# Later scores in a threaded attention, and another order of loads around a projection

## The chip, the cores and the metric

The kernel runs on one core of a Trainium2 chip. The metric is the device time in microseconds (us) of one execution, as the median of several runs. TensorE (PE) multiplies, VectorE (DVE) and ScalarE (ACT) do element work, GpSimd (POOL) small work, and SyncE (SP) issues nearly all DMA transfers, in the order of its own program.

## The reference

One decoder layer on 512 prompt rows and 8 x 8 sample rows (T = 576 rows, width 1024), float32. What matters here:

```python
h = _rmsnorm(x, g_attn[l])
z = h @ w_in                          # q, k, v, u, s, memory query, three gates
a = softmax(q1 k1 + bias) - lam * softmax(q2 k2 + bias)     # prompt: causal, 8 heads
o_da = _rmsnorm(a @ v, subln_g) * (1.0 - lam_init)          # samples: 512 paged keys + 8 new
o_mx = softmax(q_mem k_mem) @ v_mem                         # 4 heads, 256 memory tokens
merged = gate0 * (o_da @ wb0) + gate1 * (o_sg @ wb1) + gate2 * (o_mx @ wb2)
x = x + merged @ w_out                # then SwiGLU FFN and final norm
```

## The kernel before

Every dense product goes by panels. A panel is 128 output columns: 1024 x 128 weights (512 KB), streamed into one of two slots `w_raw`, split by ACT into a high part (`split_hi`, L694, which waits until the panel that used the slot is multiplied) and by DVE into a low part (`split_lo`, L1167), and multiplied by PE (L1869) as eight groups (k = 0 to 7) of six matmuls of 288 columns. The accumulator of a panel is evacuated by ACT or DVE; `acc_free` counts that. The load of panel p (`load_w`, L506) waits until the low part of panel p - 2 is made. Panels are numbered from `FIRST[stage]`. The stages that follow each other here are u, da_gate (8 panels), sg_branch (16), zm (8), da_proj (8), mx_branch (16).

**Prompt attention** is threaded between the groups of the da_gate panels and the first two of sg_branch: behind group q PE runs `p_step(q)`. There are 32 tiles (8 heads x 4 query blocks, in the order 0, 2, 1, 3 of `TILE_ORDER`, so 1, 3, 2, 4 key blocks of 128 wide). For tile n: PE writes two score maps (L2024, 64 rows of the array each) into banks 4 and 5; DVE adds the bias (`p_logits`, L1382, two instructions and a minimum each); ACT takes two exponentials (L842); DVE makes a reciprocal (L1392), a ratio (L1394) and the combination a = p1 + ratio * p2 (`p_combine`, L1400); PE transposes it (`p_turn_probs`, L2034); ACT copies it out (L851); PE multiplies with the values (`p_values`, L2043). Every eight steps the output of a head is turned (`p_turn_out`, L2015) and copied by ACT (L871). On DVE the order is logits(n+1), combine(n), [norm, split_lo]; so logits(n+2) stand ahead of combine(n+1).

**Samples.** In the 24 panels from sg_branch on, each half panel is a unit g. Sample b has its score at unit S_UNIT[b] - 1, its exponentials at S_UNIT[b], turn of the probabilities one later, values two, combination three, and the turn of its output five later. SP writes its order of loads by hand as a sorted list of (unit, kind, number): "w" weights, "k" keys and "v" values of a sample (four pages of 512 KB each; two key slots, one value slot).

**da_proj and the memory attention.** ACT and DVE split the attention output (`o_split`; DVE's part counts in `o_lo_done`), then eight panels follow. For panel n ACT does `split_hi` of panel n + 2; DVE does `split_lo` of panel n + 2, then multiplies the accumulator with the gate of panel n (L1510, this raises `acc_free`), then adds (L1513). So the low part of panel mx_branch+1 stands ahead of the last evacuation of da_proj, and that ahead of the first maximum of the memory attention (L1525). The gate `load_gate(n)` (L629, 288 KB) waits for the evacuation of panel n - 2. Memory keys and values of a sample are 1 MB each (`mem_keys` L633, `mem_values` L638, two slots each); those of samples 0 and 1 are loaded during da_proj, the others go out as slots come free. `kmT` and `vm_nat` (L656, L657, 1 MB each) are the memory keys and values of the prompt.

Of the kernel before, what the change touches and what calls it, by code (L numbers as in the profile page):

```python
# [30 lines left out]
KT = D // P  # L31
SEQ = 512
NB, TS = 8, 8
# [9 lines left out]
HEADS, DK, DV = 8, 64, 128  # L43
# [16 lines left out]
FIRST = {}  # L60
# [24 lines left out]
TILES_P = HEADS * QT  # L85
P_STEP = 2 * TILES_P + 1


S_UNIT = (2, 7, 13, 18, 24, 29, 35, 40)
S_UNITS = 2 * 24  # L90


# [5 lines left out]
def decoder_layer(nc, xT, memT, w_stream, page_table, cache_k, cache_v, mem_k, mem_v, consts,  # L98
# [3 lines left out]
    with ctx:  # L102
# [140 lines left out]
        def bank(n):  # L243
            return acc[n // 2][:, n % 2, :] if n < 4 else ps4[:, n - 4, :]
# [61 lines left out]
        def sem(name):  # L306
            return ctx.enter_context(nc.semaphore(name))
# [71 lines left out]
        o_lo_done = sem("o_lo_done")  # L379
# [15 lines left out]
        s_scores = sem("s_scores")  # L395
# [28 lines left out]
        p_oss = sem("p_oss")  # L424
# [44 lines left out]
        def wait(eng, s, value):  # L469

            if not isinstance(value, int) or value > 0:
                eng.wait_ge(s, value)
# [30 lines left out]
        def _(sp):  # L503
            def load_w(p, u, off=0):
                wait(sp, w_lo_done, p - 1)
                sp.dma_start(w_raw[:, u, :], w_stream[bass.ds(p + off, 1)].rearrange("a p n -> (a p) n"))\  # L506
                    .then_inc(w_loaded[u], 16)
# [19 lines left out]
            def key_pages(b):  # L527
                e, at_k = b % 2, page_of(b)
                for j in range(PAGES):
                    sp.dma_start(k_slot[e][:, :, j * PAGE:(j + 1) * PAGE],  # L530
                                 cache_k[bass.ds(at_k[j], 1)].rearrange("a p (h n) -> (a p) h n", h=HEADS))\
                        .then_inc(k_loaded[e], 16)

            def value_pages(b):
                at_v = page_of(b)
                for j in range(PAGES):
                    sp.dma_start(v_pg[:, j, :], cache_v[bass.ds(at_v[j], 1)].rearrange("a p n -> (a p) n"))\
                        .then_inc(v_loaded, 16)
                sp.dma_start(v_new[0:TS, :], vs_out[b * TS:(b + 1) * TS, :]).then_inc(v_new_loaded, 16)
# [67 lines left out]
            sp.wait_ge(p_pv, TILES_P)  # L607
            sp.wait_ge(v_zero, 1)
            value_pages(0)
            orders = [(2 * c - 2.5, "w", c) for c in range(2, 24)]  # L610
            orders += [(S_UNIT[b] - 6 if b > 1 else 2.5, "k", b) for b in range(1, NB)]
            orders += [(S_UNIT[b] - 3, "v", b) for b in range(1, NB)]
            for at_unit, kind, n in sorted(orders):
                if kind == "w":
                    load_w(FIRST["sg_branch"] + 2 + n, n % 2)
                elif kind == "k":
                    if n == 1:
                        sp.wait_ge(p_oss, HEADS)
                    else:
                        sp.wait_ge(s_scores, n - 1)  # L620
                    key_pages(n)
                else:
                    sp.wait_ge(s_pv, n)
                    value_pages(n)

            def load_gate(n):
                if n >= 2:
                    sp.wait_ge(acc_free[n % 2], FIRST["da_proj"] // 2 + n // 2)
                sp.dma_start(g_slot[n % 2][:, :], gate_d[n]).then_inc(gate_loaded[n % 2], 16)  # L629

            def mem_keys(b, e):
                wait(sp, m_scores, b - 1)
                sp.dma_start(km_pg[:, e], mem_k[bass.ds(b, 1)].rearrange("a p (f m) -> (a p) f m", f=KT))\  # L633
                    .then_inc(km_loaded[e], 16)

            def mem_values(b, e):
                wait(sp, m_pv, b - 1)
                sp.dma_start(vm_pg[:, e], mem_v[bass.ds(b, 1)].rearrange("a (m p) n -> (a p) m n", p=P))\  # L638
                    .then_inc(vm_loaded[e], 16)

            for n in range(2):
                load_w(FIRST["da_proj"] + 2 + n, n)
            sp.wait_ge(gate_stored, 16 * KT)
            sp.wait_ge(s_oout, NB)
            load_gate(0)
            load_gate(1)
            for n in range(2, KT):
                load_w(FIRST["da_proj"] + 2 + n, n % 2)
                load_gate(n)
                if n % 2 == 0 and n < 6:  # L650
                    mem_keys(n // 2 - 1, n // 2 - 1)
                elif n < 6:
                    mem_values(n // 2 - 1, n // 2 - 1)
            sp.wait_ge(early_stored, 48)
            sp.wait_ge(o_lo_done, 2 * KT)
            sp.dma_start(kmT[:, :, :], mkT_out.rearrange("(k p) n -> p k n", p=P)).then_inc(kv_loaded, 16)  # L656
            sp.dma_start(vm_nat[:, :, :], mv_out.rearrange("(m p) n -> p m n", p=P)).then_inc(kv_loaded, 16)  # L657

            mem_keys(2, 0)
            with sp.Fori(1, NB // 2 - 1) as i:  # L660
# [29 lines left out]
        def _(act):  # L690
# [208 lines left out]
            def s_out_all(b):  # L899
                act.wait_ge(s_pv, b + 1)  # L900
                wait(act, s_comb, b)
                nc.scalar.activation(o_all[:, :], bank(7)[:, 0:2 * DV], ACT.Copy).then_inc(s_oall, 1)

            def s_square(b):
                act.wait_ge(s_comb, b + 1)
                nc.scalar.activation(s_junk[:, :], bank(7)[0:64, 2 * DV:3 * DV], ACT.Square,
                                     accum_out=col(S_SS, 64)).then_inc(s_oss, 1)
# [22 lines left out]
            for g in range(S_UNITS):  # L930
                if g - 2 in S_UNIT:
                    s_out_all(S_UNIT.index(g - 2))
                if g - 3 in S_UNIT:
                    s_square(S_UNIT.index(g - 3))
                if g % 2:
# [922 lines left out]
        def _(pe):  # L1858
# [152 lines left out]
            def p_turn_out(h):  # L2011
                pe.wait_ge(p_onorm, h + 1)
                pe.wait_ge(p_aT, min(QT * h + 7, TILES_P))
                for i in range(QT):
                    last = nc.tensor.transpose(bank(6)[:, i * P:(i + 1) * P], o_p[:, h % 2, i * DV:(i + 1) * DV], ident)  # L2015
                last.then_inc(p_oT, 1)

            def p_score(n):
                h, i = n // QT, TILE_ORDER[n % QT]
                w = (i + 1) * P  # L2020
                wait(pe, p_logit, n)
                for c in range(2):
                    rows = slice(c * DK, (c + 1) * DK)
                    last = nc.tensor.matmul(bank(4 + c)[:, 0:w], qT[rows, h, i * P:(i + 1) * P],  # L2024
                                            kT[rows, h, 0:w], start=True, stop=True)
                last.then_inc(p_scores, 1)

            def p_turn_probs(n):
                m, i = n % 2, TILE_ORDER[n % QT]
                pe.wait_ge(p_a, n + 1)  # L2030
                wait(pe, p_aT, n)
                wait(pe, p_oout, len([h for h in range(HEADS) if 8 * h + 16 < 2 * n + 3]))
                for j in range(i + 1):
                    last = nc.tensor.transpose(bank(6)[:, j * P:(j + 1) * P], a_p[:, m, j * P:(j + 1) * P], ident)  # L2034
                last.then_inc(p_turn, 1)

            def p_values(n):
                m, h, i = n % 2, n // QT, TILE_ORDER[n % QT]
                pe.wait_ge(p_aT, n + 1)
                if n % QT == 0:  # L2040
                    wait(pe, p_copied, h)
                for j in range(i + 1):
                    last = nc.tensor.matmul(bank(7)[:, i * DV:(i + 1) * DV], aT_p[:, m, j * P:(j + 1) * P],  # L2043
                                            v_nat[:, j, h * DV:(h + 1) * DV], start=j == 0, stop=j == i)
                last.then_inc(p_pv, 1)

            def p_step(q):

                n = (q - 3) // 2
                if q % 2 == 0 and q // 2 + 1 < TILES_P:  # L2050
                    p_score(q // 2 + 1)
                if q % 2 and 0 <= n < TILES_P:
                    p_turn_probs(n)
                if q % 2 and 0 < n <= TILES_P:
                    p_values(n - 1)
                if q % 8 == 0 and 0 <= q // 8 - 2 < HEADS:
                    p_turn_out(q // 8 - 2)

            p_score(0)
            for c in range(KT):  # L2060
                slot_free("da_gate", c // 2, c % 2)
                panel(FIRST["da_gate"] + c, c % 2, h_hi, h_lo, behind=lambda k: p_step(8 * c + k))
# [67 lines left out]
            def zone_step(c, k):  # L2130
                if c < 2:
                    p_step(8 * (KT + c) + k)
                if k == KT // 2 - 1:
                    sample_step(2 * c)
                elif k == KT - 1:
                    sample_step(2 * c + 1)
# [317 lines left out]
```

## Time and profile before

| | |
|---|---|
| median of 3 runs | 1401.35 us (1396.88 to 1402.23) |
| the profiled execution's own time | 1401.35 us |
| its span in the profile | 1399.5 us |
| PE busy | 1325.4 us, 95% |
| DVE busy | 667.9 us, 48% |
| ACT busy | 523.7 us, 37% |
| DMA | 178.96 MB, mean 128 GB/s |

The busy share is that of the whole span. In a timeline the columns are the start in us, the duration, engine and line, the operation with what it writes and reads, its shape and count, and in brackets the idle time ahead of it with what ended it. Matmuls overlap: the distance between starts is what counts, not the duration.

### The profile page before, as it was taken

The numbers are of one execution on the slowest core, as the hardware profiler recorded it, in microseconds if no ns is written. First come the engines' busy times: TensorE is split into PE (matmuls) and PEld (weight loads), VectorE is DVE, ScalarE is ACT, GpSimd is POOL, SyncE is SP. The second block draws the span as 40 slices with busy tenths as digits, with TensorE's granted clock in tenths as the row PEclk, the third lists the DMA queues.
The fourth block names the chain that finished last, engine by engine and source line by source line (L and its number), as shares of the span: only waits on it lengthen the run. The fifth ranks groups of instructions, "written<-read, shape, count | busy, mean of one in ns | idle before, by whom it ended". The sixth has DMA issues, their size and how long they took to land.

```text
span 1399.5 us, 25871 instructions
## 1 busy us (share of the span) xinstructions
PE 1325.4 (95%) x9982; PEld 1242.8 (89%) x9982; DVE 667.9 (48%) x1172; ACT 523.7 (37%) x1009; POOL 52.1 (4%) x106
## 2 busy tenths in 40 slices
PE   5889999999899999999897899999899999999995
PEld 4789999999788888888895579999899999999995
DVE  5353232233466532222333333447888888863334
ACT  5342322123367622222312342235555555552220
POOL 1020000000001010100000000000000000000000
PEclk9899999999999999999999999999899999999997
DMA  5355221624122196867267602222122222212221
GB/s 200 109 179 171 93 98 61 199 102 143 58 81 75 60 297 207 282 203 247 78 238 274 268 20 86 75 90 90 61 104 106 90 90 90 90 61 91 90 90 67
DMA packets 82078, 178.96 MB, mean 128 GB/s; under 512 B 5869, under 2 KB 40941, under 8 KB 80982
## 3 DMA queue, kind: packets, MB, share of 16 engines
q1 hardware_dynamic: 80246, 170.90, 35.5%
q0 software_dynamic: 1760, 7.08, 1.4%
q8 instruction: 49, 0.80, 0.2%
q14 instruction: 23, 0.19, 0.0%
HBM read 166.13 MB, written 14.18 MB: 129 GB/s over the span
## 4 chain that ended last, share of the span: by engine, by line
PE 61%; issue 30%; DVE 4%; DMA 2%; ACT 2%; POOL 0%; SPq 0%; POOLq 0%; DVEq 0%; ACTq 0%
PE acc L1869 49%; PE ps L2024 2%; DMA vm_pg<-mem_v 2%; PE ps L2097 1%; PE ps L2043 1%; PE ps L2074 1%; DVE w_lo L1167 1%; PE acc L2239 1%; ACT w_hi L694 1%; PE ps L2034 1%; DMA b_sel<-bias_select 1%; PE ps L1896 1%; PE ps L1989 1%; PE acc L2219 1%; PE acc L2191 0%
## 5 line engine op out<-in xcount | busy, mean ns | idle before, releaser
L1167 DVE TENSOR_TENSOR w_lo<-w_raw,w_hi 128x1024 fp32r<-128x1024 f32 x144 | 176.8, 1229 | 414.8 <-ACT w_hi L694 414.0
L1869 PE MATMUL acc<-h_hi,w_hi 128*128 128x288 f32 x1152 | 259.5, 307 | 1.8 <-issue 0.8
L1869 PE MATMUL acc<-h_lo,w_hi 128*128 128x288 f32 x1152 | 248.3, 297 | 0.0
L1869 PE MATMUL acc<-h_hi,w_lo 128*128 128x288 f32 x1152 | 248.2, 297 | 0.0
L694 ACT ACTIVATE w_hi<-w_raw 128x1024 fp32r<-128x1024 f32 x144 | 151.6, 1054 | 188.7 <-PE acc L1869 108.2
L1869 PEld LDWEIGHTS acc<-h_hi,w_hi 128*128 128x128 f32 x1152 | 182.9, 189 | 19.5 <-issue 15.7
L1869 PEld LDWEIGHTS acc<-h_lo,w_hi 128*128 128x128 f32 x1152 | 185.5, 189 | 0.0
L1869 PEld LDWEIGHTS acc<-h_hi,w_lo 128*128 128x128 f32 x1152 | 185.4, 189 | 0.0
L2293 PE MATMUL acc<-xs_hi,w_hi 128*128 128x288 f32 x352 | 105.6, 300 | 5.3 <-DVE w_lo L1591 4.2
L2293 PE MATMUL acc<-xs_lo,w_hi 128*128 128x288 f32 x352 | 105.6, 300 | 0.0
L2293 PE MATMUL acc<-xs_hi,w_lo 128*128 128x288 f32 x352 | 105.6, 300 | 0.0
L2293 PE MATMUL acc<-xs_hi,w_lo_b 128*128 128x288 f32 x264 | 78.1, 296 | 0.0
L2293 PE MATMUL acc<-xs_lo,w_hi_b 128*128 128x288 f32 x264 | 77.9, 295 | 0.0
L2293 PE MATMUL acc<-xs_hi,w_hi_b 128*128 128x288 f32 x264 | 77.6, 294 | 0.0
L2320 PE MATMUL acc<-g_lo,w_hi 128*128 128x288 f32 x352 | 76.5, 299 | 0.0
L1869 PE MATMUL acc<-m_hi,w_hi 128*128 128x256 f32 (+1 forms) x256 | 67.9, 306 | 8.2 <-DVE w_lo L1167 3.4
L2293 PEld LDWEIGHTS acc<-xs_hi,w_hi 128*128 128x128 f32 x352 | 67.6, 192 | 5.7 <-DVE w_lo L1591 4.4
L2293 PEld LDWEIGHTS acc<-xs_lo,w_hi 128*128 128x128 f32 x352 | 67.6, 192 | 0.0
L2293 PEld LDWEIGHTS acc<-xs_hi,w_lo 128*128 128x128 f32 x352 | 67.4, 191 | 0.0
L1869 PE MATMUL acc<-m_hi,w_lo 128*128 128x256 f32 (+1 forms) x256 | 65.8, 298 | 0.0
L1869 PE MATMUL acc<-m_lo,w_hi 128*128 128x256 f32 (+1 forms) x256 | 65.8, 298 | 0.0
L2320 PE MATMUL acc<-g_hi_main,w_hi 128*128 128x288 f32 x304 | 65.7, 297 | 0.0
(317 smaller groups left out, 2365.2 us busy)
## 6 DMA issues: line engine op xcount, KB each, us to landing
w_raw<-w_stream SPq DMA_DIRECT2D x166, 512.0 KB, 3.3
v_pg<-cache_v SPq DMA_DIRECT2D x32, 512.0 KB, 5.3
w_raw_b<-w_stream SPq DMA_DIRECT2D x22, 512.0 KB, 3.9
k_even<-cache_k SPq DMA_DIRECT2D x16, 512.0 KB, 6.2
k_odd<-cache_k SPq DMA_DIRECT2D x16, 512.0 KB, 6.6
km_pg<-mem_k SPq DMA_DIRECT2D x8, 1024.0 KB, 7.0
vm_pg<-mem_v SPq DMA_DIRECT2D x8, 1024.0 KB, 7.9
x_sb<-xT SPq DMA_DIRECT2D x8, 576.0 KB, 9.3
```

Of the source, the lines that this page charges most:

```text
L694: nc.scalar.activation(w_hi[:, u, :], w_raw[:, u, :], ACT.Copy).then_inc(w_hi_done, 1)
L1167: nc.vector.tensor_tensor(w_lo[:, u, :], w_raw[:, u, :], w_hi[:, u, :].bitcast(F32), ALU.subtract)\
L1869: last = nc.tensor.matmul(acc[a][:, c, 0:n], w[:, u, k * P:(k + 1) * P], x[:, k0 + k, c * n:(c + 1) * n], start=start and k == 0 and t == ...
L1896: last = nc.tensor.transpose(bank(4 + u)[:, j * P:(j + 1) * P], turn[:, u, j * P:(j + 1) * P], ident)
L1989: nc.tensor.matmul(bank(4 + u)[:, j * P:(j + 1) * P], s_nat[:, j, n * P:(n + 1) * P], sg_w[:, n, :], start=True, stop=True)
L2024: last = nc.tensor.matmul(bank(4 + c)[:, 0:w], qT[rows, h, i * P:(i + 1) * P], kT[rows, h, 0:w], start=True, stop=True)
L2034: last = nc.tensor.transpose(bank(6)[:, j * P:(j + 1) * P], a_p[:, m, j * P:(j + 1) * P], ident)
L2043: last = nc.tensor.matmul(bank(7)[:, i * DV:(i + 1) * DV], aT_p[:, m, j * P:(j + 1) * P], v_nat[:, j, h * DV:(h + 1) * DV], start=j == 0, ...
L2074: last = nc.tensor.matmul(bank(4 + c)[rows, 0:HK], q_blk[:, h, :], k_slot[e][:, h, c * HK:(c + 1) * HK], start=lane == 0, stop=lane == 1)
L2097: last = nc.tensor.matmul(bank(7)[rows, 0:256], pT_s[:, j * P + 32 * g:j * P + 32 * g + 32], v, start=j == 0, stop=j == PAGES)
L2293: last = nc.tensor.matmul(pair_bank(j, s), w[:, k * P:(k + 1) * P], x[:, k, X_KIND[j], :], start=BANK_START[j] and k == 0 and t == 0, stop ...
L2320: last = nc.tensor.matmul(acc[a][:, c, 0:HT], w[:, u, k * P:(k + 1) * P], x[:, c * HT:(c + 1) * HT], start=start and k == 0 and t == 0, st ...
```

## The change

Three edits: the score of tile n+2 moves from step 2n+2 to step 2n+3, behind turn and values; five samples move by one unit, and the loads around them are sorted otherwise; and SP issues the loads of the da_proj stage in another order.

```diff
-S_UNIT = (2, 7, 13, 18, 24, 29, 35, 40)
+S_UNIT = (2, 7, 13, 19, 24, 30, 36, 41)
@@ SP
             value_pages(0)
-            orders = [(2 * c - 2.5, "w", c) for c in range(2, 24)]
-            orders += [(S_UNIT[b] - 6 if b > 1 else 2.5, "k", b) for b in range(1, NB)]
+            sp.wait_ge(p_oss, HEADS)
+            key_pages(1)
+            orders = [(2 * c - 1, "w", c) for c in range(2, 24)]
+            orders += [(S_UNIT[b] - 6 if b > 2 else S_UNIT[0], "k", b) for b in range(2, NB)]
             orders += [(S_UNIT[b] - 3, "v", b) for b in range(1, NB)]
...
-                    if n == 1:
-                        sp.wait_ge(p_oss, HEADS)
-                    else:
-                        sp.wait_ge(s_scores, n - 1)
+                    sp.wait_ge(s_scores, n - 1)
                     key_pages(n)
...
-            for n in range(2):
-                load_w(FIRST["da_proj"] + 2 + n, n)
             sp.wait_ge(gate_stored, 16 * KT)
             sp.wait_ge(s_oout, NB)
             load_gate(0)
             load_gate(1)
-            for n in range(2, KT):
-                load_w(FIRST["da_proj"] + 2 + n, n % 2)
-                load_gate(n)
-                if n % 2 == 0 and n < 6:
-                    mem_keys(n // 2 - 1, n // 2 - 1)
-                elif n < 6:
-                    mem_values(n // 2 - 1, n // 2 - 1)
+            sp.wait_ge(o_lo_done, 2 * KT)
+            for e in range(2):
+                load_w(FIRST["da_proj"] + 2 + 2 * e, 0)
+                load_gate(2 + 2 * e)
+                load_w(FIRST["da_proj"] + 3 + 2 * e, 1)
+                load_gate(3 + 2 * e)
+                mem_keys(e, e)
+                mem_values(e, e)
+            load_w(FIRST["da_proj"] + 6, 0)
+            load_gate(6)
+            load_w(FIRST["da_proj"] + 7, 1)
+            load_gate(7)
             sp.wait_ge(early_stored, 48)
-            sp.wait_ge(o_lo_done, 2 * KT)
             sp.dma_start(kmT[:, :, :], mkT_out.rearrange("(k p) n -> p k n", p=P)).then_inc(kv_loaded, 16)
             sp.dma_start(vm_nat[:, :, :], mv_out.rearrange("(m p) n -> p m n", p=P)).then_inc(kv_loaded, 16)
+            stream(FIRST["da_proj"] + 8, FIRST["mx_branch"] + 2)
@@ PE
             def p_step(q):
                 n = (q - 3) // 2
-                if q % 2 == 0 and q // 2 + 1 < TILES_P:
-                    p_score(q // 2 + 1)
+                if q == 1:
+                    p_score(1)
                 if q % 2 and 0 <= n < TILES_P:
                     p_turn_probs(n)
                 if q % 2 and 0 < n <= TILES_P:
                     p_values(n - 1)
+                if q % 2 and 0 <= n < TILES_P - 2:
+                    p_score(n + 2)
                 if q % 8 == 0 and 0 <= q // 8 - 2 < HEADS:
                     p_turn_out(q // 8 - 2)
```

## Rows read from the trace of the kernel before

**Rows 1.** The page: busy time of PE, DVE, ACT; the weight loads.
```profile
PE 1325.4 (95%) x9982; PEld 1242.8 (89%) x9982; DVE 667.9 (48%) x1172; ACT 523.7 (37%) x1009; POOL 52.1 (4%) x106
...
w_raw<-w_stream SPq DMA_DIRECT2D x166, 512.0 KB, 3.3
```
**Rows 2.** Timeline of PE in the da_gate stage: groups and what stands between.
```profile
410.06 0.52 PE L1869 MATMUL acc<-h_hi,w_hi 128*128 128x288 f32 x2
...
411.04 0.49 PE L2024 MATMUL ps<-kT,qT 64*128 64x128 f32 x4
411.46 0.54 PE L1869 MATMUL acc<-h_hi,w_hi 128*128 128x288 f32 x2
...
412.37 0.38 PE L2034 MATMUL ps<-cst,a_p 128*128 128x128 f32 x2
...
415.00 0.66 PE L2015 MATMUL ps<-cst,scaled 128*128 128x128 f32 x4
...
416.53 0.63 PE L2034 MATMUL ps<-cst,a_p 128*128 128x128 f32 x4
```
**Rows 3.** Timeline of DVE, same stage: first logits and combine of three tiles.
```profile
374.00 0.56 DVE L1382 CUSTOM_DVE_ANT_0 logit_p<-ps,square 128x384 f32<-128x384 f32 x1 [1.75 <-PE ps L2024]
...
375.46 0.35 DVE L1400 SCALAR_TENSOR_TENSOR a_p<-logit_p,small 128x128 f32<-128x128 f32 x1
378.24 0.42 DVE L1382 CUSTOM_DVE_ANT_0 logit_p<-ps,square 128x256 f32<-128x256 f32 x1 [2.43 <-PE ps L2024]
...
379.44 0.62 DVE L1400 SCALAR_TENSOR_TENSOR a_p<-logit_p,small 128x384 f32<-128x384 f32 x1
381.20 0.69 DVE L1382 CUSTOM_DVE_ANT_0 logit_p<-ps,square 128x512 f32<-128x512 f32 x1 [1.15 <-PE ps L2024]
...
382.93 0.48 DVE L1400 SCALAR_TENSOR_TENSOR a_p<-logit_p,small 128x256 f32<-128x256 f32 x1
```
**Rows 4.** Timeline of PE at the start of the da_gate stage.
```profile
372.30 1.65 PE L2024 MATMUL ps<-kT,qT 64*128 64x384 f32 x4 [4.34 <-DVE small L1382]
373.88 0.85 PE L1869 MATMUL acc<-h_hi,w_hi 128*128 128x288 f32 x2
```
**Rows 5.** Timelines of SP, ACT and DVE in the da_proj stage.
```profile
705.64 0.32 SPq L629 DMA_DIRECT2D gate<-gate_d  x1
...
715.43 1.06 ACT L694 ACTIVATE w_hi<-w_raw 128x1024 fp32r<-128x1024 f32 x1 [5.34 <-PE acc L1869]
...
717.66 0.75 DVE L1510 SCALAR_TENSOR_TENSOR scaled<-gate,acc 128x576 f32<-128x576 f32 x1
...
721.83 1.06 ACT L694 ACTIVATE w_hi<-w_raw 128x1024 fp32r<-128x1024 f32 x1 [5.34 <-PE acc L1869]
...
751.12 0.42 DVE L1525 TENSOR_REDUCE small<-ps 128x1 f32<-128x256 f32 x1
```
**Rows 6.** Timeline of SP: issue of page, weight and memory loads.
```profile
498.28 5.67 SPq L530 DMA_DIRECT2D k_odd<-cache_k  x4
...
652.55 1.91 SPq L537 DMA_DIRECT2D v_pg<-cache_v  x4
...
655.05 31.20 SPq L506 DMA_DIRECT2D w_raw<-w_stream  x5
...
738.06 0.38 SPq L656 DMA_DIRECT2D kmT<-mkT_out  x1
738.48 0.58 SPq L657 DMA_DIRECT2D vm_nat<-mv_out  x1
```
**Rows 7.** DMA issues at 655.05, 738.06 and 738.48: KB, us to landing.
```profile
w_raw<-w_stream SPq DMA_DIRECT2D x1, 512.0 KB, 7.5
...
kmT<-mkT_out SPq DMA_DIRECT2D x1, 1024.0 KB, 8.5
vm_nat<-mv_out SPq DMA_DIRECT2D x1, 1024.0 KB, 10.6
```
**Rows 8.** Timeline of PE at the end of panel 3 of sg_branch.
```profile
519.88 0.27 PE L2112 MATMUL ps<-cst,o_s 64*128 64x64 f32 x1
```

## Prediction

> **What bounds the kernel now.** I read the page first: the matmul engine is busy 95% of the span [rows 1], so time is lost or won only where that engine (PE) waits or where its order of work changes. The reader should then go to three stages of the trace. First the stage of the eight da_gate panels (from 372 us on), where prompt attention is threaded between groups of six matmuls; the timeline of PE shows what each threaded piece costs [rows 2], and that of VectorE (DVE) shows the chain from a tile's scores to the probabilities that PE turns [rows 3]. PE never waits there, apart from the start [rows 4]. Second the 24 panels from sg_branch on, with the samples; PE shows no wait there either. Third the eight da_proj panels, 6.40 us each (715.43 to 721.83), and the memory attention behind them [rows 5], with the transfers, their issue and the times that they take [rows 6, 7].
>
> **Part 1, p_step.** Step q is one group of six matmuls plus what is threaded behind it. Before, the score of tile n+2 stands at step 2n+2, and turn(n) and values(n-1) at 2n+3. After, all three stand at 2n+3, score last. Nothing is added or removed; 30 scores move a step later.
> What PE saves: from the group that follows values to the score is 0.98 us (410.06 to 411.04), from the group that follows a score to the turn 0.91 us (411.46 to 412.37) [rows 2]. A bare group is 0.80 us, an eighth of a 6.40 us panel [rows 5]. So two groups cost 1.89 us before; after, they are neighbours, 0.91 + 0.80 = 1.71 us, and 0.18 us less is spent. But the score now stands directly behind values, and that passage is not in the trace: 0 at least, 0.18 at most; I take the middle, 0.09.
> What it may cost: on DVE, logits(n+2) stand ahead of combine(n+1), and turn(n+1) waits for that combine. Before, score(n+2) had three groups and turn(n), values(n-1) between itself and turn(n+1). Now it has two groups, 1.71 us. The chain is: DVE starts 0.12 us after the score has ended (373.88 to 374.00) [rows 3, 4]; logits, reciprocal, ratio and combine take 374.00 to 375.81 = 1.81 us (three blocks of logits, one of combine), 378.24 to 380.06 = 1.82 us (two and three), 381.20 to 383.41 = 2.21 us (four and two) [rows 3]; and PE starts after DVE, which I price at the same 0.12 us (0 at least). That is 2.05, 2.06 and 2.45 us, all above 1.71: each becomes a wait of PE. For the fourth kind (one block of logits, four of combine) the chain is shorter, six block lengths against seven, but its window also holds the turn of a head's output and ScalarE's copy of it, 415.00 to 416.53 = 1.53 us [rows 2]. Before: 0.98 + 1.53 = 2.51; after: 0.91 + 1.53 = 2.44.
> Against the old windows: +0.16, +0.17, +0.56 and -0.07 us for 7, 8, 8 and 7 tiles: 1.1 + 1.4 + 4.5 - 0.5 = 6.5 us. With 30 x 0.09 = 2.7 us: 9.2 us. At the start, score(1) waits 4.34 us for the first logits [rows 4]; it now stands behind one group more, which fills 0.80 us of that wait. Sum: **+8.4 us**. Bounds: passage and return lag at nothing, 6.5 - 23 x 0.12 - 0.8 = 2.9; passage at 0.18 and no gain at the start, 6.5 + 5.4 = 11.9.
> PE's own cost at such passages is where a rule bears: the Trainium skill ("TensorEngine Tiling (Array Packing)", section Key Properties) says that a change of the tiling mode drains the engine. The score works on 64 rows and everything around it on 128, so the number of such changes stays the same, which speaks against a gain; by that rule the passage would cost nearly its upper bound, and the sum would be +11 us instead of +8.4.
>
> **Part 2, S_UNIT and the orders.** Five samples move by one unit (half a panel); work is unchanged. Distances of six put the score of one sample and the output turn of the last into one step; there are four such pairs instead of three. One passage less, at most 0.18 us; I count 0. The keys of sample 1 and 2 now go out ahead of the weights of panel sg_branch+4: eight transfers of 512 KB. Those of sample 1 go out from 498.28 now [rows 6], and those of sample 2 right behind. At 2.5 us per 1 MB (below) 4 MB are 10 us, the weights 1.25 more, 2.0 to start: landed at about 511.6, split by 513.9. Panel 4 begins right behind the output turn of sample 0, at 519.88 to 520.15 [rows 8]. About 6 us to spare: 0. Were it gone, each us late is one us of PE. The other loads keep two units or more: a value load waits for the values of the sample before and has five half panels.
>
> **Part 3, the order of transfers in da_proj.** Before, SP sends per panel: weights (two panels ahead), gate, one 1 MB transfer of memory keys or values. A panel is 6.40 us; the split of its weights starts as soon as the panel two before is done. After: weights of panels 2 and 3 wait for the o_da split; then per pair of panels: weights, gate, weights, gate, keys, values. Two things follow. A gate load waits for the evacuation of the panel two before it (acc_free), and that stands on DVE behind the split of the panel's weights sent just before: weights landed, then split_hi, split_lo and evacuation, 715.43 to 718.41 = 3.0 us [rows 5], then the gate, then the next weights. And the weights of panels 4 and 6 now stand behind a gate and 2 MB.
> Landing times: weights alone 3.3 us [rows 1]. The second MB of kmT and vm_nat lands 738.48 + 10.6 - 738.06 - 8.5 = 2.5 us after the first [rows 6, 7], so 0.5 MB are 1.25 us and a start is about 2.0 us. A gate (288 KB, 0.7 us) and weights issued 0.35 us after it: 0.35 + 0.7 + 3.3 = 4.35 us. Gate, keys, values, weights (2.9 MB): 6.9 + 2.0 = 8.9 us at least; weights behind four value pages landed 655.05 + 7.5 - 652.55 = 10.0 us after the first of 2.6 MB [rows 6, 7], which scales to 11.0; I take 9.7. Last gate, kmT, vm_nat and two weights: 0.4 + 0.4 + 10.6 + 2.5, less 1.25 for the weights that stood ahead before: 12.7 at least, 15 at most, I take 13.2.
> The path: gate 2 goes out at 705.64 as before [rows 5]; weights 3 at 706.0, landed 710.0; panel 1 evacuated 713.0. Weights 4 land at 713.0 + 9.7 = 722.7; evacuation 725.7, against 721.83 when panel 4 could begin [rows 5]: PE waits 3.9 us. Weights 5: 725.7 + 4.35 = 730.05, evacuation 733.05. Weights 6: 742.75, evacuation 745.75, against panel 5's end at 733.05 + 6.40 = 739.45: a second wait, of 6.3 us. Weights 7: 750.1, evacuation 753.1. Then the loads of mx_branch+0 and +1 stand behind kmT and vm_nat: 753.1 + 13.2 = 766.3. These two count, because ScalarE and DVE split mx_branch+1 and evacuate panel 7 ahead of the first maximum of the memory attention. That maximum comes at 751.12, 3.7 us after panel 7 has ended at 747.43 [rows 5] (721.83 + 4 x 6.40). After: 766.3 + 3.7 = 770.0. **+18.9 us**, and everything behind it moves along, since the loads of keys and values that bound the memory attention go out after the first scores and values there. Bounds: the two bulk terms at 8.9 and 11.0, the rest at theirs: 18.9 - 2 x 0.8 - 0.5 = +16.8 and 18.9 + 2 x 1.3 + 1.8 = +23.3. PE itself begins panel 7 at 753.1 and ends it at 759.5, before the weights land, so the path at the end runs over DMA, ScalarE and DVE.
> What hid these loads before: weights 4 went out just ahead of gate 2, so at about 705.3, landed some 3.3 us later, and were split at 715.43, 6.8 us after that. The new order delays them by 14.
> The path rests on transfers of one queue being served in order. The row behind four value pages shows it: 7.5 us, against 3.3 for weights alone [rows 1, 7]. The Trainium skill ("DMA: Bandwidth & Descriptors", section Queues, rings and completion order) says that each DMA engine consumes the descriptors of a ring in order. By that rule the sum is the one above; if transfers shared the engines instead, it would be that of the second rival.
>
> **Sum.** 8.4 + 0 + 18.9 = +27.3 us. The profiled execution took 1401.35 us (span 1399.5), which is also the median of the three runs: 1429.
>
> **Rivals.**
> (a) PE does not wait for DVE in part 1, because I have missed slack there. Then -0.18 x 30 + 2.7 - 0.8 = -3.5 us, with part 3: +15.4, 1417. For it: no wait is seen before. Against it: three chains measured above the 1.71 us.
> (b) Weights are not held up behind bulk: say 3.6 us from issue, a little over the 3.3 of a weight load in general. Then weights 4 land at 718.1 (issued 714.5), 5 at 725.5, 6 at 733.5, 7 at 741, and the gate waits still stretch a pair of panels from 12.8 to about 15 us; panel 7 ends 3.4 us late. Sum +11.8, 1413. Against it: the 7.5 us.
> (c) Not slower: the mechanism of (b), at part 1's lower bound of 2.9: +6.3, 1408, within what can be told apart. It decides when weights land less than 4 us after issue with 2 MB ahead and the chain of DVE costs under 3.6 us in all.
> (d) The bulk of part 3 is slower than I take it, at the upper bounds: 23.3 + 11.9, 1437.
>
> **How the numbers follow.** Forecast 0.60, (a) 0.13, (b) 0.10, (c) 0.07, (d) 0.07, and 0.03 for a gain that I don't see. Range 1412 to 1438: from just under (b) to (d). About 0.5% (7 us) is what a measurement can tell from no change: faster 0.03, same 0.07, slower 0.90.
>
> **What would show it.** Part 1: PE waits of 0.3 to 0.7 us at turns (L2034), released by DVE's combine (L1400); a head takes 1.2 us longer than before. Part 2: no wait of PE from 495 to 690. Part 3: two waits of PE, at panels 4 and 6, released by DVE; weights landing 8 us or more after issue; the first maximum of the memory attention (L1525) some 65 us after the issue of gate 2, against 751.12 - 705.64 = 45.5 before [rows 5]. Wrong would be: a stretch that stays at 45.5, which refutes part 3; heads as short as before, which refute part 1.

## The result, and the profile after

The changed kernel takes 1438.45 us (median of four runs, 1437.15 to 1443.91) where the kernel before took 1401.69 (four runs, 1396.88 to 1402.23): ratio 1.0277 (95% interval 1.0243 to 1.0312; ratios here are worked out from all runs, so they differ a little from the quotient of the two medians). It is slower, as forecast, but by 37 us where 27 were forecast: just outside the range of 1412 to 1438. The profiled execution took 1437.26 us, with a span of 1435.4 against 1399.5. Lines up to the edits in p_step stand two numbers further down after than before (L1869 is L1871, L2024 is L2026, L2034 is L2036).

The page of the kernel after: busy time of each engine, then the splits of the weights on ACT (busy, mean ns of one | idle time before them, and what ended it).
```profile
PE 1332.8 (93%) x9982; PEld 1245.0 (87%) x9982; DVE 666.9 (46%) x1172; ACT 524.8 (37%) x1009; POOL 49.9 (3%) x106
...
L696 ACT ACTIVATE w_hi<-w_raw 128x1024 fp32r<-128x1024 f32 x144 | 151.7, 1054 | 225.3 <-DMA w_raw<-w_stream 84.3
```
The instruction counts are those of [rows 1]; PE is busy 7.4 us more (part of that is a lower granted clock, below), and the other 28.5 us of the longer span are idle time.

Where the time went is read from three stages, cut at the same instructions in both traces: from the first waiting score of the da_gate stage to the issue of sample 0's value pages, from there to the split of o_da, and from there to the first maximum of the memory attention (L1525). The stages grow from 120.11 to 129.81, from 198.92 to 207.88 and from 59.79 to 79.10 us: **+9.7, +9.0 and +19.3**, where the prediction had +8.4, 0 and +18.9. The rest of the span is unchanged (648.4 and 648.1), and the start, ahead of any edit, was 1.8 us shorter in this execution: 9.7 + 9.0 + 19.3 - 1.8 - 0.3 = 35.9, the difference of the spans.

Two of these differences are about 1 us too small, because of the clock. Stages 1 and 3 each begin at a wait of PE that both kernels have, and PE runs at the lower granted clock behind it, for a longer or a shorter time. In the first 5.82 us of stage 1 (from 372.30 and from 370.52) the mean granted clock was 0.51 before and 0.72 after; in 9 us from the start of da_proj (693.50 and 710.38) it was 0.70 and 0.81. The unedited stage 1 shows both cases: 120.1 to 120.5 us in the seven executions with the longer stretch, 119.0 to 119.1 in the three with the shorter one; the unedited stage 3 likewise, 59.8 to 60.1 in six and 58.9 in three. The kernel after had the shorter stretch twice. Like against like, part 1 cost some **+10.7** (129.81 - 119.06) and part 3 **+20.2** (79.10 - 58.93).

PE's waits of the kernel after, from 380 to 488 us and then from 490 to 705 (engine, line, what it waited for: us in total, times, longest). Before, the first window had none, and the second only the 3.7 us at the start of da_proj (the wait for `o_da_lo`, L1481), which the kernel after has as well, behind 705. The last row of the second window still belongs to stage 1. The rows list only the waits for a_p of about 0.5 us; the shorter ones of the other tiles show in the distances of starts.
```profile
PE ps L2036 <- DVE a_p L1402: 3.7, 7, 0.5
```
```profile
PE ps L2089 <- ACT square L898: 3.6, 1, 3.6
PE ps L2116 <- DVE o_s L1450: 2.6, 2, 2.2
PE ps L2036 <- DVE a_p L1402: 0.5, 1, 0.5
```
In the whole span, two more are new (before, the wait for p_mb was 4.0 us and none was for scaled):
```profile
PE acc L1871 <- DVE scaled L1512: 10.2, 3, 5.0
...
PE ps L2186 <- ACT p_mb L979: 9.8, 1, 9.8
```

**Stage 1**, timeline of PE after, two steps of one head (start, us; in brackets the wait and its releaser):
```profile
424.40 1.13 PE L2026 MATMUL ps<-kT,qT 64*128 64x512 f32 x4
425.46 0.54 PE L1871 MATMUL acc<-h_hi,w_hi 128*128 128x288 f32 x2
...
427.85 0.44 PE L2036 MATMUL ps<-cst,a_p 128*128 128x128 f32 x2 [0.52 <-DVE a_p L1402]
428.13 0.83 PE L2045 MATMUL ps<-v_nat,aT_p 128*128 128x128 f32 x6
428.89 0.49 PE L2026 MATMUL ps<-kT,qT 64*128 64x128 f32 x4
```
and of DVE in the same stretch:
```profile
425.57 0.69 DVE L1384 CUSTOM_DVE_ANT_0 logit_p<-ps,rms_b 128x512 f32<-128x512 f32 x1 [1.93 <-PE ps L2026]
...
427.31 0.48 DVE L1402 SCALAR_TENSOR_TENSOR a_p<-logit_p,small 128x256 f32<-128x256 f32 x1
```
Two groups stand between a score and the turn (425.46 to 427.85 = 2.39 us). DVE begins 0.11 us after the score has ended and needs 2.2 us up to the combine's end; PE turns as soon as that is done. A head takes 15.60 us now (six heads, 393.19 to 486.81) and took 14.13 (393.51 to 478.27).

**Stage 2**, timeline of SP after (issue of a load; the second number is the time that the issue took):
```profile
505.35 6.46 SPq L530 DMA_DIRECT2D k_odd<-cache_k  x4
514.62 4.52 SPq L530 DMA_DIRECT2D k_even<-cache_k  x4
519.18 1.58 SPq L506 DMA_DIRECT2D w_raw<-w_stream  x1
523.18 1.90 SPq L537 DMA_DIRECT2D v_pg<-cache_v  x4
525.12 0.37 SPq L539 DMA_DIRECT2D v_new<-vs_out  x1
525.54 0.56 SPq L506 DMA_DIRECT2D w_raw<-w_stream  x1
```
the DMA issue of 525.54 (KB each, us to landing), which is near the 7.5 us of the weights behind four value pages in [rows 7]:
```profile
w_raw<-w_stream SPq DMA_DIRECT2D x1, 512.0 KB, 7.9
```
and ACT, with PE behind it:
```profile
533.52 1.06 ACT L696 ACTIVATE w_hi<-w_raw 128x1024 fp32r<-128x1024 f32 x1 [6.86 <-DMA w_raw<-w_stream]
...
534.68 0.72 ACT L898 ACTIVATE square<-square,small 128x520 f32<-128x520 f32 x1
...
535.54 1.12 PE L2089 MATMUL ps<-cst,square 128*128 128x128 f32 x4 [3.64 <-ACT square L898]
```
PE does not wait for these weights, which its next panel needs later. It waits for the exponentials of a sample, which stand behind the split of the weights in ACT's program, and so does the copy of the last sample's output (L914, 534.48), for which this turn waits too. Behind the wait PE also ran slower (window, us, busy time and instructions of PE, PEld, DVE, ACT, POOL; then granted clock, DMA share, GB/s):
```profile
531.50:535.50 4.00, 0.40 (x4) 0.16 (x2) 0.89 (x1) 1.97 (x4) 0.00 (x0) 0.84 0.41 166
535.50:541.50 6.00, 5.96 (x27) 5.88 (x28) 1.63 (x5) 0.00 (x0) 0.00 (x0) 0.54 0.29 90
```
A granted clock of 0.54 is nearly the lower level (1.2 of 2.4 GHz). Pairs of matmuls start 0.48 us apart there and 0.27 us apart otherwise. Nine such pairs (536.5 to 541.0) cost 9 x 0.21 = 1.9 us, with the turn some 2.4. Waits of 6.2 us and these 2.4 make up 8.6 of the stage's 9.0.

**Stage 3**, timeline of SP after, between the first late gate and the last loads:
```profile
721.66 0.32 SPq L628 DMA_DIRECT2D gate<-gate_d  x1
...
728.97 0.32 SPq L628 DMA_DIRECT2D scaled<-gate_d  x1
729.33 0.43 SPq L632 DMA_DIRECT2D km_pg<-mem_k  x1
729.80 0.44 SPq L637 DMA_DIRECT2D vm_pg<-mem_v  x1
730.29 0.46 SPq L506 DMA_DIRECT2D w_raw<-w_stream  x1
742.53 0.33 SPq L628 DMA_DIRECT2D gate<-gate_d  x1
...
770.96 0.33 SPq L628 DMA_DIRECT2D scaled<-gate_d  x1
```
and the issue of 730.29, then the maximum that ends the stage (DVE):
```profile
w_raw<-w_stream SPq DMA_DIRECT2D x1, 512.0 KB, 9.2
```
```profile
787.31 0.42 DVE L1527 TENSOR_REDUCE small<-ps 128x1 f32<-128x256 f32 x1
```
From gate 2 (721.66) to that maximum are 65.65 us, against 45.5 before [rows 5] and the forecast "some 65". That is 20.2 us more, the like-for-like cost of part 3.

### The profile page after: what moved, and what is told of

It is laid out like the page before. It is cut to its first block, busy times and chain, and to the rows that moved or that the text cites. A ratio compares the mean times of both kernels' runs of the same rounds, so it can differ in the third digit from the quotient of the medians.

```text
span 1435.4 us, 25874 instructions
## 1 busy us (share of the span) xinstructions
PE 1332.8 (93%) x9982; PEld 1245.0 (87%) x9982; DVE 666.9 (46%) x1172; ACT 524.8 (37%) x1009; POOL 49.9 (3%) x106
## 4 chain that ended last, share of the span: by engine, by line
PE 50%; issue 30%; DVE 7%; DMA 6%; ACT 3%; SPq 2%; POOL 0%; POOLq 0%; DVEq 0%; ACTq 0%
PE acc L1871 39%; DMA w_raw<-w_stream 4%; PE ps L2026 2%; DVE logit_p L1384 2%; ACT w_hi L696 2%; DMA vm_pg<-mem_v 2%; DVE w_lo L1169 1%; PE ps L2045 1%; PE ps L2101 1%; PE ps L2036 1%; PE acc L2243 1%; DVE a_p L1402 1%; SPq L530 1%; PE ps L2078 1%; SPq L524 1%
## 5 line engine op out<-in xcount | busy, mean ns | idle before, releaser
L1871 PE MATMUL acc<-h_hi,w_hi 128*128 128x288 f32 x1152 | 257.9, 305 | 1.8 <-issue 0.8
L1871 PE MATMUL acc<-h_lo,w_hi 128*128 128x288 f32 x1152 | 248.6, 297 | 0.0
L1871 PE MATMUL acc<-h_hi,w_lo 128*128 128x288 f32 x1152 | 248.5, 297 | 0.0
L1871 PEld LDWEIGHTS acc<-h_hi,w_hi 128*128 128x128 f32 x1152 | 183.9, 190 | 22.2 <-issue 18.3
L1871 PEld LDWEIGHTS acc<-h_lo,w_hi 128*128 128x128 f32 x1152 | 185.8, 189 | 0.0
L1871 PEld LDWEIGHTS acc<-h_hi,w_lo 128*128 128x128 f32 x1152 | 185.7, 189 | 0.0
L1871 PE MATMUL acc<-m_hi,w_hi 128*128 128x256 f32 (+1 forms) x256 | 66.8, 301 | 7.9 <-DVE w_lo L1169 3.4
L2324 PE MATMUL acc<-g_hi_main,w_lo 128*128 128x288 f32 x304 | 65.4, 296 | 0.0
L1871 PE MATMUL acc<-m_hi,w_lo 128*128 128x256 f32 (+1 forms) x256 | 65.0, 294 | 0.0
```

The source lines that it names most:

```text
L1871: last = nc.tensor.matmul(acc[a][:, c, 0:n], w[:, u, k * P:(k + 1) * P], x[:, k0 + k, c * n:(c + 1) * n], start=start and k == 0 and t == ...
L2324: last = nc.tensor.matmul(acc[a][:, c, 0:HT], w[:, u, k * P:(k + 1) * P], x[:, c * HT:(c + 1) * HT], start=start and k == 0 and t == 0, st ...
```

## Experiments

Each kernel was timed beside the kernel before on the same chip; "stage" is the stretch defined above, of the profiled execution. Where nothing of a stage is edited, it measures 119.0 to 120.5 (stage 1), 198.8 to 198.9 (stage 2) and 58.9 to 60.1 us (stage 3). The scatter of stages 1 and 3 is that of the clock; a stage is compared below with those that had the same stretch of the lower clock, about 120.2 or 119.06 us in stage 1 and 59.9 or 58.9 in stage 3.

**The three parts alone.** e1_scores has only the new p_step:
```
-if q % 2 == 0 and q // 2 + 1 < TILES_P:
-    p_score(q // 2 + 1)
+if q == 1:
+    p_score(1)
 ...
+if q % 2 and 0 <= n < TILES_P - 2:
+    p_score(n + 2)
```


> Part 1 alone (scores moved to the step of turn and values), the rest as before. Theory A: the waits of TensorE for VectorE's combine are what the da_gate stage lost (the first issue of value pages came 9.7 us later, counted from the first wait of that stage): +9 to +10 us. Rival B: the losses belong together (a late attention delays the loads of the samples, which is what part 2 showed): then less than the sum of the parts is found in the single ones, and this alone gives up to +18 us. Rival C: the new passages on TensorE itself cost it, and the waits are hidden: +9 us too, but then with waits of under 0.1 us at the turns.

Measured: 1408.27 against 1399.49 us, ratio 1.0069 (1.0045 to 1.0093); stage 1 took 129.75 (+10.7, with the shorter stretch), and PE waited 4.2 us, 8 times, at turns for a_p. Part 1 costs what it cost in the whole.

e2_samples has only the new S_UNIT and the new orders:
```
-S_UNIT = (2, 7, 13, 18, 24, 29, 35, 40)
+S_UNIT = (2, 7, 13, 19, 24, 30, 36, 41)
 ...
-orders = [(2 * c - 2.5, "w", c) for c in range(2, 24)]
-orders += [(S_UNIT[b] - 6 if b > 1 else 2.5, "k", b) for b in range(1, NB)]
+sp.wait_ge(p_oss, HEADS)
+key_pages(1)
+orders = [(2 * c - 1, "w", c) for c in range(2, 24)]
+orders += [(S_UNIT[b] - 6 if b > 2 else S_UNIT[0], "k", b) for b in range(2, NB)]
 ...
```


> Part 2 alone (S_UNIT and the sorted order of loads in the sample stage). Theory A: loads of weights that go out late make ScalarE wait in split_hi, with the exponentials and the output of a sample behind it in its program, and TensorE waits for those: +9 us, with two waits of TensorE, at the turn of sample 1's probabilities and at the turn of sample 3's output. Rival B: it needs the late start that part 1 gives (the keys of sample 1 go out late): then below +3 us here.

Measured: 1409.94 against 1399.49, ratio 1.0073 (1.0050 to 1.0096); stage 2 took 209.30 (+10.4). Its new waits of PE:
```profile
PE ps L2084 <- ACT square L895: 4.5, 1, 4.5
...
PE ps L2111 <- DVE o_s L1447: 2.4, 1, 2.4
```
The 9.0 us that the prediction had at nothing belong to this part and to no interplay with the others.

e3_projection has only the new order of da_proj's transfers:
```
+for e in range(2):
+    load_w(FIRST["da_proj"] + 2 + 2 * e, 0)
+    load_gate(2 + 2 * e)
+    load_w(FIRST["da_proj"] + 3 + 2 * e, 1)
+    load_gate(3 + 2 * e)
+    mem_keys(e, e)
+    mem_values(e, e)
```


> Part 3 alone (order of loads in the da_proj stage). Theory A (weights behind a gate wait and 2 MB, then the two panels of mx_branch behind 2 MB more): +19 us, as worked out before. Rival B: part of that was the state in which the changed samples left the queue: below +15 us.

Measured: 1421.48 against 1399.49, ratio 1.0152 (1.0117 to 1.0188); stage 3 took 79.76 (+19.9, with the longer stretch). The three ratios add up to 0.69 + 0.73 + 1.52 = 2.9% against 2.8% for the whole: within the intervals the parts are additive.

**Part 1, what makes PE late.** e4_combine_first is e1_scores with DVE's combine of a tile ahead of the logits of the next one:
```
+p_combine(n)
 p_logits(n + 1)
-p_combine(n)
```


> Part 1 alone, and on VectorE combine(n) ahead of logits(n+1) instead of behind them. Theory A (the chain logits(n+2), combine(n+1) is what TensorE waits for): the waits at the turns go; new ones of a few tenths of a us may come at the scores, which now wait for logits that have just begun. -3 to +4 us against before, and at least 5 us faster than part 1 alone. Rival C (the passages on TensorE cost it, not the chain): +9 us, as part 1 alone. Rival D (the wait only moves to the scores): +6 to +12 us, with waits of TensorE at the scores as long as those at the turns were.

Measured: 1399.83 against 1399.49, ratio 0.9993 (0.9974 to 1.0011); stage 1 took 119.61 (against 120.2, with the longer stretch), and PE's waits at turns are gone. Timeline of PE (the same tile as above):
```profile
424.12 0.53 PE L1869 MATMUL acc<-h_hi,w_hi 128*128 128x288 f32 x2
...
425.82 0.38 PE L2034 MATMUL ps<-cst,a_p 128*128 128x128 f32 x2
426.04 0.83 PE L2043 MATMUL ps<-v_nat,aT_p 128*128 128x128 f32 x6
426.80 0.49 PE L2024 MATMUL ps<-kT,qT 64*128 64x128 f32 x4
```
Two groups take 1.70 us (forecast 1.71), and the values of three blocks, with the passage to the score, 0.76. Before, the values of three blocks led into a group after 0.59 us:
```profile
426.71 0.83 PE L2043 MATMUL ps<-v_nat,aT_p 128*128 128x128 f32 x6
427.30 0.52 PE L1869 MATMUL acc<-h_hi,w_hi 128*128 128x288 f32 x2
```
The passage costs 0.17 us. The place of the scores costs nothing measurable once DVE's order allows it; it gains nothing either, since the neighbours save 0.19 us a step and the passage gives 0.17 back. A head takes 14.15 us, against 14.13 before.

**Part 2, which edit.** e5_units_only has the new S_UNIT alone; the key orders keep their old formula.
```
-S_UNIT = (2, 7, 13, 18, 24, 29, 35, 40)
+S_UNIT = (2, 7, 13, 19, 24, 30, 36, 41)
```


> The new S_UNIT alone; the formula that sorts the loads is the old one. Theory A (weights that go out late, with ScalarE's and VectorE's work for the samples behind their splits): within 2 us of before, no wait of TensorE over 0.5 us in the sample stage. Rival B (the shifted samples bring the waits): +4 us or more.

Measured: 1400.93 against 1400.34, ratio 1.0008 (0.9988 to 1.0028); stage 2 is 0.14 us shorter. That agrees with the "at most 0.18" for the saved passage, though a difference this small is not told from none. (Four samples move by one unit, the fourth and the last three; the description of the change and the prediction say five.)

e6_orders_only has the new orders under the old S_UNIT.
```
-orders = [(2 * c - 2.5, "w", c) for c in range(2, 24)]
+key_pages(1)
+orders = [(2 * c - 1, "w", c) for c in range(2, 24)]
 ...
```


> The new formula for the order of loads alone, with the old S_UNIT. Theory A: +7 to +10 us, with a wait of TensorE of some 4 us at the turn of sample 1's probabilities. Rival B (the shifted samples bring the waits): within 3 us of before.

Measured: 1412.61 against 1400.34, ratio 1.0081 (1.0046 to 1.0115); stage 2 took 213.18 (+14.3), more than the 7 to 10 expected and more than in e2_samples (+10.4): under the old units PE waits 8.3 us in this stage (5.1 for o_s, 3.2 for the exponentials), against 6.9 there. The cost is that of the orders.

e7_weights_early is part 2 whole, but the weights keep their old due times (here against e2_samples).
```
-orders = [(2 * c - 1, "w", c) for c in range(2, 24)]
+orders = [(2 * c - 2.5, "w", c) for c in range(2, 24)]
```


> Part 2 with the weights sorted at 2c - 2.5 as before; the keys of samples 1 and 2 still go out ahead (sample 2 now behind the first of these weights). Theory A1 (the later place of the weights is the cause): within 2 us of before. Theory A2 (the 4 MB of keys ahead are the cause): +5 us or more.

Measured: 1397.87 against 1400.34, ratio 0.9985 (0.9966 to 1.0004); stage 2 took 198.80. PE has no new wait, and ACT waits for no weights between 490 and 690 us. With the old due times the weights of panel sg_branch+4 go out between the two sets of keys (sample 1 at 501.82, weights at 507.65, sample 2 at 512.17). So the run shows that the keys of sample 1 ahead of these weights, and those of sample 2 early, cost nothing; it does not show it for both sets ahead.

e8_weights_late_only is the kernel before with nothing but the late weights.
```
-orders = [(2 * c - 2.5, "w", c) for c in range(2, 24)]
+orders = [(2 * c - 1, "w", c) for c in range(2, 24)]
```


> As before, with only the weights sorted at 2c - 1 instead of 2c - 2.5. Theory A1 (the later place of the weights is the cause): +7 to +10 us. Theory A2 (the 4 MB of keys ahead are the cause): within 3 us of before.

Measured: 1406.48 against 1400.34, ratio 1.0039 (1.0022 to 1.0057); stage 2 took 205.56 (+6.6, a little under the 7 to 10 expected), with this wait of PE:
```profile
PE ps L2112 <- DVE o_s L1448: 5.0, 2, 2.6
```
The run has the old S_UNIT, so its like is e6_orders_only: late weights alone cost 6.6 of the 14.3 us there, about half. The early keys add the rest, but only on top of late weights.

e12_samples_first is e2_samples with the sample's exponentials (ACT) and norm (DVE) ahead of the split of the same unit. It asks whether the order on ACT and DVE carries the cost.
```
@@ ACT
+if g in S_UNIT:
+    s_exp_probs(S_UNIT.index(g))
 if g % 2:
     zone_panel(g // 2)
 ...
-if g in S_UNIT:
-    s_exp_probs(S_UNIT.index(g))
@@ DVE
+if g - 4 in S_UNIT:
+    s_norm(S_UNIT.index(g - 4))
 if g % 2:
     zone_panel(g // 2)
 ...
-if g - 4 in S_UNIT:
-    s_norm(S_UNIT.index(g - 4))
```


> Part 2 alone, as measured at about +10 us, but ScalarE takes a sample's exponentials and VectorE a sample's norm ahead of the panel of the same unit instead of behind it. The loads are as late as before this edit. Theory A (late weights hurt because in-order engines have the samples' work behind the split, not because TensorE runs out of weights): the two waits of TensorE in the sample stage go, the stage is 1 to 3 us over 198.9 us and not 10 over; ScalarE still waits for the same loads. Rival (TensorE runs out of split weights itself): the stage stays 6 us or more too long, with waits of TensorE at the first matmul of a panel.

Measured: 1404.57 against 1400.06, ratio 1.0035 (1.0015 to 1.0056); stage 2 took 206.23 (+7.3). Expected were 1 to 3 us; the edit took back only 3. PE's waits that are left:
```profile
518.87 0.27 PE L2111 MATMUL ps<-cst,o_s 64*128 64x64 f32 x1 [1.19 <-DVE o_s L1447]
...
525.66 1.09 PE L2084 MATMUL ps<-cst,square 128*128 128x128 f32 x4 [3.12 <-ACT qT L911]
```
and ACT:
```profile
524.25 1.06 ACT L693 ACTIVATE w_hi<-w_raw 128x1024 fp32r<-128x1024 f32 x1 [3.96 <-issue]
525.22 0.30 ACT L911 ACTIVATE qT<-ps,small 128x64 f32<-128x64 f32 x1
```
The releaser is now the output of the last sample, which still stood behind the split, since this edit moved only the exponentials on ACT. On DVE, too, the norm still stood behind the low part of the unit before (517.34, then o_s at 518.48). The weights came as late as before this edit: ACT still waited 20.2 us for them. No panel's first matmul waited, so the weights were in time for PE itself. That agrees with the order on ACT and DVE as carrier, but the run doesn't show the whole cost removed; a kernel with s_output moved as well was not tried.

**Part 3, which load.** e9_bulk_behind is e3_projection with each 2 MB of memory keys and values behind the weights of panels 4 and 6:
```
 load_w(FIRST["da_proj"] + 4, 0)
+mem_keys(0, 0)
+mem_values(0, 0)
 load_gate(4)
 ...
```


> Part 3 alone, with each pair of memory loads (2 MB) moved from ahead of the weights of panels 4 and 6 to behind them; kmT and vm_nat still go ahead of the two panels of mx_branch. Theory A (the 2 MB ahead of the weights delay them; the gate waits alone are covered): the waits of TensorE at panels 4 and 6 go, what stays is the wait for mx_branch's weights: +5 to +9 us. Rival B (the chain gate, weights, split, evacuation is too long by itself): waits at panels 4 to 7 stay, +10 us or more.

Measured: 1411.70 against 1400.98, ratio 1.0089 (1.0057 to 1.0120); stage 3 took 69.95 (+11.0, with the shorter stretch), nearly half of the 20.2 taken back and more left than the 5 to 9 expected. The waits for scaled shrank but did not go; left are three of them and one of 8.1 us for p_mb:
```profile
PE ps L2190 <- ACT p_mb L985: 8.1, 1, 8.1
...
PE acc L1877 <- DVE scaled L1518: 4.5, 3, 2.4
```
e10_branch_ahead sends mx_branch's first weights ahead of kmT and vm_nat as well:
```
 load_gate(7)
+stream(FIRST["da_proj"] + 8, FIRST["mx_branch"] + 2)
 sp.wait_ge(early_stored, 48)
```


> As the run with the memory loads behind the weights, and the two panels of mx_branch ahead of kmT and vm_nat. Theory A: within 3 us of before. Rival B: +4 us or more.

Measured: 1407.27 against 1400.98, ratio 1.0048 (1.0032 to 1.0064); stage 3 took 64.12 (+4.2, more than expected). The wait for p_mb is back at 4.2 us (4.0 before); left are 3.2 us of waits for scaled, at panels 5, 6 and 7. SP and ACT show why:
```profile
721.02 0.33 SPq L629 DMA_DIRECT2D gate<-gate_d  x1
721.39 0.57 SPq L506 DMA_DIRECT2D w_raw<-w_stream  x1
```
```profile
727.07 1.06 ACT L702 ACTIVATE w_hi<-w_raw 128x1024 fp32r<-128x1024 f32 x1 [8.00 <-DMA w_raw<-w_stream]
```
Weights 5 go out behind gate 4, which waits for an evacuation, and behind 2 MB still under way since 714.81: split 5.7 us after their issue, where a load alone lands in 3.3 [rows 1].

e11_all_mended is the changed kernel with all three mends (e4_combine_first, e7_weights_early, e10_branch_ahead).
```
+p_combine(n)
 ...
+orders = [(2 * c - 2.5, "w", c) for c in range(2, 24)]
 ...
+stream(FIRST["da_proj"] + 8, FIRST["mx_branch"] + 2)
```


> The changed kernel with all three causes taken away: combine ahead of logits on VectorE, weights of the sample stage sorted at 2c - 2.5, weights of da_proj and mx_branch ahead of the bulk. If the three causes are all there is: -3 to +3 us against before. If something was missed: +5 us or more.

Measured: 1407.03 against 1400.98, ratio 1.0043 (1.0022 to 1.0065). Stages 1 and 2 are back (119.72 and 198.86); stage 3 took 65.47, +5.6. It misses what was expected; the remainder lies wholly in da_proj and is the chain of gates that e10_branch_ahead shows. No version tried beats the kernel before beyond its interval.

## Why the prediction was right, and where it was wrong

**Part 1 (+8.4, measured +9.7, like for like +10.7): right in mechanism, one term too small.** The waits came at the turns named and from the combine named, and e4_combine_first removes them by DVE's order alone. By the rows after, the window of two groups is 1.99 us for two kinds of tile and 2.39 for the third, against 1.70 without waits: +0.29, +0.29, +0.69. The turn behind a wait takes another 0.06 us (427.85 to 428.13 = 0.28, against 425.82 to 426.04 = 0.22 in e4_combine_first). Together that is +0.35, +0.35 and +0.75, where the working had 2.05, 2.06 and 2.45 less 1.71, so +0.34, +0.35 and +0.74. The fourth kind didn't wait, as forecast (its group with the copy took 1.12 us after and 1.11 before). The term that was mis-sized is the passage from values to score, taken at the middle, 0.09 us, and measured at 0.17, nearly its upper bound of 0.18. In a head of four tiles the savings and the passages come to +0.02 us (14.15 against 14.13) where the working had -0.25; over the seven to eight heads of the stage that is 2 of the 2.3 us between 8.4 and 10.7. That the plain reading of the two profiles, +9.7, lies nearer to the forecast is luck of the clock. By the rule that the prediction took from the Trainium skill ("TensorEngine Tiling (Array Packing)", section Key Properties), that a change of tiling mode drains the engine, this passage would have stood at nearly 0.18; the 0.17 us agree.

**Part 2 (0, measured +9.0): this is the step that failed.** "About 6 us to spare" was itself too much. From the issue of sample 1's keys to the landing of the weights of panel sg_branch+4 it had 13.3 us (498.28 to 511.6); in the kernel after these took 20.2 (505.35 to 525.6, where ACT had waited 5.48 us for them). SP needed 6.5 us to issue the first keys, looked up page numbers until 514.62, needed 4.5 for the second keys, and the weights landed 6.4 us after their issue. Their low part was done at 527.92, and PE came to the output turn ahead of this panel at 528.23: 0.3 us to spare, with a wait of 0.35.

What cost most is "The other loads keep two units or more". I asked when PE needs the weights. But the split of a panel's weights stands in ACT's and DVE's programs ahead of a sample's exponentials, output and norm; a load is due when these engines come to the split, because all that is queued behind it waits too. In the kernel before, the weights of panel sg_branch+5 went out ahead of the value pages:
```profile
504.60 0.93 SPq L506 DMA_DIRECT2D w_raw<-w_stream  x1
510.09 2.10 SPq L537 DMA_DIRECT2D v_pg<-cache_v  x4
```
After, they went out at 525.54, directly behind five value transfers, landed 7.9 us later and held up the exponentials to 534.68, and PE to 535.54. A second such case (weights issued 599.79, split 607.19, DVE's scaling of the sample's output 609.42 behind it) cost 2.2 us. e8_weights_late_only shows that the 1.5 units of delay alone cost 6.6 us, about half of what the orders cost under the same units.

I had read "weights behind four value pages: 7.5 us" and used it in part 3 only. ACT's waits for weights between 490 and 690 us tell the cases apart: none before and none in e7_weights_early, but 27.0 us after, 26.6 in e2_samples, 29.6 in e6_orders_only and 25.3 in e8_weights_late_only. They don't measure the cost, though: it depends on what is queued behind. How much of it is the order on ACT and how much on DVE stays open, since e12_samples_first moved only a part.

**Part 3 (+18.9, measured +19.3, like for like +20.2): right in its path, with sizes that missed both ways.** PE waited at panel 4 (4.83 us, 3.9 forecast) and at panel 6 (4.97, 6.3 forecast), and 0.35 us at panel 7; the sum, 10.2 us, is the forecast one, which is partly luck. Weights behind gate and bulk landed 10.5 us after the gate (728.97 to 739.45; 9.7 taken) the first time, and 9.2 us the second. From gate 2 to gate 7 the chain took 49.3 us (47.5 forecast), from there to the split of mx_branch+1 at 782.29 11.3 us (13.2), and on to the maximum 5.0 us (3.7, since DVE had the work of two panels before it): the misses of +1.8, -1.9 and +1.3 partly cancel. Queue order carries it. The trace agrees with what the prediction took from the Trainium skill ("DMA: Bandwidth & Descriptors", section Queues, rings and completion order), that a ring's descriptors are consumed in order: weights behind 2 MB took 9.2 us from issue to landing, against 3.3 alone. e9_bulk_behind and e10_branch_ahead take back 9 and 7 of the 20 us one after the other; 4.2 stay.

**The rivals.** (a), no wait in part 1, is refuted by the rows and by e1_scores. (b) and (c), no hold-up behind bulk, are refuted by the 9.2 us. (d), the upper bounds of parts 1 and 3, gave 1437, near the time measured but for another reason. The range had no case for a loss in part 2, and so its upper end was 0.45 us too low.

## What to carry to other kernels

A prefetch is due not when the matmul needs the data but when the first in-order engine reaches the instruction that consumes it, and the price of lateness is whatever stands behind that instruction. So for every load that is moved later, look up the first consumer and list what is queued behind it. And price each load with what stands ahead of it in its queue, in every stage that is touched, not only in the one where it caught the eye.

## What the runs showed of the hardware

- A passage from matmuls over 128 rows to a score over 64 rows, directly behind them, cost 0.17 us (0.76 against 0.59 us for the same values ahead of a group).
- After a wait of 3.64 us PE's granted clock stood at 0.54 for 6 us, and the matmuls took 0.48 us a pair instead of 0.27.
- The same wait does not always cost the same clock. Behind the wait of 4.34 us that opens stage 1, two groups and a score took 4.24 us in the kernel before and 1.0 to 1.1 us less in three other executions of the same code; that alone moves the stage between 120.2 and 119.06 us. Two profiles are compared only after such stretches are matched.
- The issue of transfers takes SP a varying time. Four pages of 512 KB took from 1.9 us (523.18) up to 8.1 us, and what stands behind them in SP's program goes out only after that; no run isolates what it depends on:
```profile
603.21 8.11 SPq L530 DMA_DIRECT2D k_odd<-cache_k  x4
611.36 1.64 SPq L506 DMA_DIRECT2D w_raw<-w_stream  x1
```
- The look-up of a page's number on SP costs 0.26 us for the register load and 0.15 for the arithmetic. Four stand ahead of each set of four pages; those ahead of 514.62 ran from 511.9 to 514.1, some 2.2 us in which SP issues nothing:
```profile
L524 SPq TENSOR_LOAD <-pages x16: 262/265/483, 498.0 to 522.5; - x16
L524 SPq FUSED_REGOPS  x16: 147/152/159, 498.3 to 522.8; - x16
```
